# First tile's norm, transposes, first query weights and first keys of the expert stage issued inside the mixer stage

## The diff under test

Inside the mixer stage, once tile 0 of x is complete, ScalarE squares it and takes the root, VectorE scales the modulation row and writes the normalised tile between its additions for tile 0 and tile 1, and TensorE transposes it behind the last output product into two banks that attention has left; ScalarE copies it out. SyncE loads the first head's query weights (1 MB) once the second modulation no longer needs that memory, and half of the keys (512 KB, heads 0 to 3) at the start of the mixer stage, ahead of the mixer's own weights; the row g1 moves by 1024 columns to make room. The expert stage of layer 0 drops these steps and raises the semaphores directly; it still squares and roots tile 1, and loads the other half of the keys.

```diff
--- before.py
+++ after.py
@@ -329,7 +329,7 @@
         uT = m.sb("uT", [P, GROUPS, CTX])
         vv = rows[:].rearrange("p (t c) -> p t c", c=AW)
         vS = m.sb("vS", [P, NT, NKV * HD])
-        g1 = early.space[:, 2 * DC * D : 2 * DC * D + D]
+        g1 = early.space[:, 2 * DC * D + D :]
         once = early.hTn[:].rearrange("p b c t -> p (b c t)")
         sq, qraw = (once[:, n * 2 * HT : (n + 1) * 2 * HT].rearrange("p (b t) -> p b t", b=2) for n in range(2))
         stdq = m.sb("stdq", [P, 2, HT])
@@ -373,6 +373,8 @@
         bias1_in, part_done, mod_added, mod_stored = (
             m.sem(x) for x in ("bias1_in", "part_done", "mod_added", "mod_stored")
         )
+        n2_sq, n2_root, n2_ready, n2_turned = (m.sem(x) for x in ("n2_sq", "n2_root", "n2_ready", "n2_turned"))
+        n2_T = MM[:, 0:2, :].rearrange("p a b -> p (a b)")
         y_ready, y_done, dve_step, act_step = m.sem("y_ready"), m.sem("y_done"), m.sem("dve_step"), m.sem("act_step")
 
 
@@ -388,6 +390,7 @@
             @block.sync
             def _(sp):
                 norm.load(nc, sp, io, mod_dram, 0)
+                sp.dma_start(early.keys0, io["keysT"][0][:, 0:HEADS, :]).then_inc(early.k0_in, 16)
                 w = io["ab_w_in"][0].rearrange("(c p) n -> p c n", p=P)
                 sp.dma_start(WA[:], w[:, :, 0:D]).then_inc(wa_in, 16)
                 sp.dma_start(WB[:], w[:, :, D : 2 * D]).then_inc(wb_in, 16)
@@ -423,6 +426,9 @@
                 for n in range(2, NPART):
                     sp.wait_ge(part_done, n - 1)
                     load_part(n)
+                sp.wait_ge(part_done, NPART)
+                src = io["peer_wqT"][0, 0].rearrange("p (c n) -> p c n", c=DC)
+                sp.dma_start(early.wq0, src).then_inc(early.q0_in, 16)
                 sp.wait_ge(mod_added, COLS * TURNS)
                 o = mod_dram[:, 1].rearrange("s j d -> s (j d)").rearrange("s (t c n) -> c s t n", c=COLS, n=CW)
                 for c in range(COLS):
@@ -502,6 +508,19 @@
                             probT[par][:, 0 : nk // P, :].rearrange("p (a k) q -> p a k q", k=k3),
                             MM[:, 0 : nk // P // k3, 0 : k3 * P].rearrange("p a (k q) -> p a k q", q=P),
                         ).then_inc(pt_ready, 1)
+                act.wait_ge(y_done, 2)
+                junk = attn[:, 0:2, :].rearrange("p a b -> p (a b)")[:, 0:D]
+                nc.scalar.activation(junk, X[:, 0, :], ACT.Square, accum_out=early.root0[:, 0:1]).then_inc(n2_sq, 1)
+                act.wait_ge(n2_sq, 1)
+                nc.scalar.activation(
+                    early.root0[:, 1:2], early.root0[:, 0:1], ACT.Sqrt, bias=eps[:, 0:1], scale=1.0 / D
+                ).then_inc(n2_root, 1)
+                act.wait_ge(n2_turned, 1)
+                for q in range(2):
+                    nc.scalar.copy(
+                        early.hTn[:, 0, 4 * q : 4 * q + 4, :],
+                        n2_T[:, 512 * q : 512 * q + 512].rearrange("p (c q) -> p c q", c=4),
+                    )
 
             @block.vector
             def _(dve):
@@ -619,6 +638,21 @@
                         )
                     )
                     nc.vector.tensor_tensor(X[:, t, cols], X[:, t, cols], tmp, ALU.add).then_inc(y_done, 1)
+                    if n == 1:
+                        gain, A, B = (rows[:, i * D : (i + 1) * D] for i in range(3))
+                        dve.wait_ge(rows_in, 48)
+                        st.then(
+                            nc.vector.scalar_tensor_tensor(out=A, in0=A, scalar=1.0, in1=gain, op0=ALU.add, op1=ALU.mult)
+                        )
+                        dve.wait_ge(n2_root, 1)
+                        st.then(nc.vector.reciprocal(early.root0[:, 1:2], early.root0[:, 1:2]))
+                        row = early.h[:, 0, :]
+                        st.then(
+                            nc.vector.scalar_tensor_tensor(
+                                out=row, in0=X[:, 0, :], scalar=early.root0[:, 1:2], in1=A, op0=ALU.mult, op1=ALU.mult
+                            )
+                        )
+                        nc.vector.tensor_tensor(row, row, B, ALU.add).then_inc(n2_ready, 1)
 
             @block.tensor
             def _(pe):
@@ -766,6 +800,10 @@
                             start=(k == 0), stop=(k == DC - 1),
                         )
                     ins.then_inc(y_ready, 1)
+                pe.wait_ge(n2_ready, 1)
+                for k in range(DC):
+                    ins = nc.tensor.transpose(n2_T[:, k * P : (k + 1) * P], early.h[:, 0, k * P : (k + 1) * P], ident[:])
+                ins.then_inc(n2_turned, 1)
 
 
 
@@ -784,6 +822,10 @@
         self.space = m.sb("space", [P, 2 * KEYS * HEADS * (DC + 1)])
         self.h, self.hTn, self.EW = m.sb("h", [P, 2, D]), m.sb("hTn", [P, 2, DC, P]), m.sb("EW", [P, 2, DC, P])
         half = 2 * KEYS * HEADS * DC // 4
+        self.root0 = m.sb("root0", [P, 2])
+        self.wq0 = self.space[:, 0 : 2 * KEYS * DC].rearrange("p (c n) -> p c n", c=DC)
+        self.keys0 = self.space[:, 4 * half : 4 * half + HEADS * KEYS].rearrange("p (s n) -> p s n", n=KEYS)
+        self.q0_in, self.k0_in = m.sem("q0_in"), m.sem("k0_in")
         self.Wo = [
             self.space[:, (2 + h) * half : (3 + h) * half].rearrange("p (k n) -> p k n", k=DC) for h in range(2)
         ]
@@ -1011,8 +1053,11 @@
                         src = io["peer_wqT"][layer, hd].rearrange("p (c n) -> p c n", c=DC)
                         sp.dma_start(wq[:, hd, :, :], src).then_inc(wq_in[hd], 16)
 
-                load_queries([0])
-                sp.dma_start(keys[:], io["keysT"][layer]).then_inc(keys_in, 16)
+                if early is None:
+                    load_queries([0])
+                    sp.dma_start(keys[:], io["keysT"][layer]).then_inc(keys_in, 16)
+                else:
+                    sp.dma_start(keys[:, HEADS:, :], io["keysT"][layer][:, HEADS:, :]).then_inc(keys_in, 16)
                 sp.dma_start(iota[:], io["iota"]).then_inc(keys_in, 16)
                 if early is None:
                     load_queries(range(1, HEADS))
@@ -1082,7 +1127,11 @@
                         rstd[:, a:b], ss[:, a:b], ACT.Sqrt, bias=eps[:, 0:1], scale=1.0 / D
                     ).then_inc(std_ready, 1)
 
-                for a, b in ((0, 1), (1, M if early is None else 2)):
+                if early is not None:
+                    act.sem_inc(hT_ready, 2)
+                    act.sem_inc(sq_done, 1)
+                    act.sem_inc(std_ready, 1)
+                for a, b in ((0, 1), (1, M)) if early is None else ((1, 2),):
                     for t in range(a, b):
                         square(t, UV[:, t % RING, 0:D])
                     root(a, b)
@@ -1220,7 +1269,8 @@
 
                 if early is not None:
                     est = Steps(act, eact_step)
-                copy_hT(0)
+                if early is None:
+                    copy_hT(0)
                 copy_query(0)
                 copy_scores(0)
                 if early is None:
@@ -1440,11 +1490,14 @@
                             st.then(nc.vector.tensor_tensor_scan(h_, a_, u_, 0.0, ALU.mult, ALU.add))
                             nc.vector.tensor_copy(early.hend[:, d, b : b + 1], h_[:, CTX - 1 : CTX]).then_inc(escanned, 1)
 
-                dve.wait_ge(rows_in, 48)
-                scale_row()
-                dve.wait_ge(std_ready, 1)
-                st.then(nc.vector.reciprocal(rstd[:, 0:1], rstd[:, 0:1]))
-                normalise(0)
+                if early is None:
+                    dve.wait_ge(rows_in, 48)
+                    scale_row()
+                    dve.wait_ge(std_ready, 1)
+                    st.then(nc.vector.reciprocal(rstd[:, 0:1], rstd[:, 0:1]))
+                    normalise(0)
+                else:
+                    dve.sem_inc(h_ready, 1)
                 b = M if early is None else 2
                 dve.wait_ge(std_ready, 2)
                 st.then(nc.vector.reciprocal(rstd[:, 1:b], rstd[:, 1:b]))
@@ -1520,7 +1573,7 @@
                 def query(j, hd):
                     c = turn_of[j, hd]
                     pe.wait_ge(hT_ready, 2 * j + 2)
-                    pe.wait_ge(wq_in[hd], 16)
+                    pe.wait_ge(early.q0_in if early is not None and hd == 0 else wq_in[hd], 16)
                     if c >= 2:
                         pe.wait_ge(q_copied, c - 1)
                     for s in range(2):
@@ -1605,7 +1658,11 @@
                                 )
                             ins.then_inc(eri_ready, 1)
 
-                transpose_h(0)
+                if early is None:
+                    transpose_h(0)
+                else:
+                    pe.sem_inc(tr_ready, 1)
+                    pe.wait_ge(early.k0_in, 16)
                 query(0, 0)
                 pe.wait_ge(keys_in, 32)
                 score(0, 0)
```

## The computation

```
x = x + g1 * y                       # y: output projection of the mixer
x = x + g2 * peer_ffn(modulate(rmsnorm(x, norm2_g[layer]), sh2, sc2), ...)

def peer_ffn(h, wq, keys, u_tab, v_tab):       # per block of 128 tokens
    q = (tb @ wq).reshape(128, 8, 2, 128)      # 8 heads, two halves
    s = einsum('thsd,hskd->thsk', q, keys)
    v_half, i_half = top_k(s, 16)              # per half
    cand = v_half[..., 0, :, None] + v_half[..., 1, None, :]
    top_s, pos = top_k(cand, 16)               # 16 experts per token and head
    gate = softmax(top_s)
    ue, ve = take(u_tab, eidx), take(v_tab, eidx)
    act = gelu(einsum('td,ted->te', tb, ue)) * gate
    return einsum('te,ted->td', act, ve)
```

## Baseline

| what | value |
|---|---|
| time, median of 3 | 4050.48 us (4047.55 to 4052.79) |
| the profiled execution's own time | 4054.9 us |
| its span in the profile | 4053.1 us |
| granted TensorE clock, mean | 0.845 |
| busy: TensorE, VectorE, ScalarE, GpSimd | 69%, 64%, 32%, 37% |
| gathers' DMA queue, share of 16 engines | 80.3% |
| first gather issued | 478.8 us |
| last context output product read by VectorE | 451.4 us |
| granted clock 405 to 451 / 451 to 459 / 459 to 462.5 / 479 to 506 us | 1.00 / 0.82 / 0.50 / 0.73 |

### One profiled run, no edit

One profiled execution on the slowest core, in us unless ns is written; L12 is line 12 of the kernel. 1 busy time (PEld: TensorE's weight loads), 2 busy tenths in 40 slices (PEclk: granted clock), 3 DMA queues, 4 the chain that ended last, 5 costly groups with the idle time before them and its releaser, 6 DMA issues. The chain is left out here.

```text
span 4053.1 us, 45648 instructions
## 1 busy us (share of the span) xinstructions
PE 2780.4 (69%) x15856; PEld 1155.5 (29%) x15856; DVE 2599.9 (64%) x5962; ACT 1288.9 (32%) x4067; POOL 1508.7 (37%) x1284
## 2 busy tenths in 40 slices
PE   2998796767566666666678866876666666665554
PEld 0565332323222222223222323543322222221111
DVE  1155467787667676768756644647887667666444
ACT  1122124433222232232436522713333222222222
POOL 0000134454444444444444441004454444444443
PEclk7998898898888788788899987987888788878777
DMA  8116599999999999999999996329999999999998
GB/s 338 72 64 214 193 400 414 416 407 417 421 418 419 416 410 421 420 410 413 421 420 388 413 421 264 121 104 411 415 418 406 419 419 411 419 417 417 419 419 343
DMA packets 219927, 1475.91 MB, mean 364 GB/s; under 512 B 29136, under 2 KB 29392, under 8 KB 51760
## 3 DMA queue, kind: packets, MB, share of 16 engines
q0 software_dynamic: 184320, 1342.26, 80.3%
q1 hardware_dynamic: 35376, 130.73, 8.5%
HBM read 1470.70 MB, written 2.20 MB: 363 GB/s over the span
## 5 line engine op out<-in xcount | busy, mean ns | idle before, releaser
L1068 POOL DMA_INDIRECT peer_UV<-in_peer_uv,peer_experts x1280 | 1508.5, 1179 | 2513.6 <-PE peer_psY L1632 1650.9
L1632 PE MATMUL peer_psY<-peer_UV,peer_diag 64*64 64x512 f32 x10240 | 1648.7, 765 | 1101.1 <-ACT peer_diag L1131 1066.2
L1464 DVE CUSTOM_DVE_ANT_0 peer_UV<-peer_UV,early_h 128x1024 f32<-128x1024 f32 x768 | 937.6, 1223 | 567.0 <-DMA peer_UV<-in_peer_uv,peer_experts 565.6
L1632 PEld LDWEIGHTS peer_psY<-peer_UV,peer_diag 64*64 64x64 f32 x10240 | 381.9, 157 | 2170.3 <-ACT peer_diag L1131 1709.4
L1464 DVE CUSTOM_DVE_ANT_0 peer_UV<-peer_UV,peer_h 128x1024 f32<-128x1024 f32 x512 | 625.8, 1224 | 404.7 <-DMA peer_UV<-in_peer_uv,peer_experts 403.4
L1113 ACT ACTIVATE peer_act_out<-peer_dots 128x2 f32<-128x2 f32 x640 | 130.3, 204 | 2013.1 <-DVE peer_dots L1464 2012.7
L1131 ACT ACTIVATE peer_diag<-all_fold,peer_wgt 128x64 f32<-128x64 f32 x1280 | 375.3, 340 | 21.5
L1121 ACT ACTIVATE peer_wgt<-peer_act_out,peer_gate 128x1 f32<-128x1 f32 x1280 | 307.1, 287 | 22.0
L1528 PEld LDWEIGHTS peer_psq<-early_hTn,early_space 128*128 128x128 f32 x1536 | 184.8, 200 | 54.9 <-issue 51.7
L1528 PE MATMUL peer_psq<-early_hTn,early_space 128*128 128x128 f32 x1536 | 193.5, 286 | 1.2 <-ACT early_hTn L1093 1.2
L1585 PE MATMUL peer_psA<-early_space,early_EW 128*128 128x512 f32 (+1 forms) x320 | 141.8, 547 | 0.0
(11 more groups left out here) (250 smaller groups left out, 2366.2 us busy)
## 6 DMA issues: line engine op xcount, KB each, us to landing
mod_W<-in_mod_wT SPq DMA_DIRECT2D x12, 2048.0 KB, 23.5
early_space<-in_mod_wT SPq DMA_DIRECT2D x48, 512.0 KB, 6.0
peer_UV<-in_peer_uv,peer_experts POOLq DMA_INDIRECT x1280, 11.1
early_EW<-in_rg_w_inT SPq DMA_DIRECT2D x20, 512.0 KB, 7.9
early_space<-in_rg_w_inT SPq DMA_DIRECT2D x20, 512.0 KB, 3.4
early_space<-in_ab_w_in SPq DMA_DIRECT2D x2, 4096.0 KB, 23.0
early_space<-in_peer_wqT SPq DMA_DIRECT2D x8, 1024.0 KB, 11.9
peer_wq<-in_peer_wqT SPq DMA_DIRECT2D x8, 1024.0 KB, 13.7
```

Of the source, the lines that this page charges most:

```text
L1068: pool.indirect_dma_start(UV[:, g % RING, :], None, uv_tab, bass.IndirectOffsetOnAxis(ap=experts[:, j % 2, s : s + 1], axis=0)).then_inc(u ...
L1464: nc.vector.tensor_tensor_reduce(UV[:, r, 0:D], UV[:, r, 0:D], h[:, j % 2, :], 1.0, 0.0, ALU.mult, ALU.add, dots[:, g % DOTS : g % DOTS + ...
L1632: ins = nc.tensor.matmul(psY[held, i, :], diag[rows, g % DIAGS, :], UV[rows, g % RING, D + PART * c : D + PART * c + PART], start=(hd == 0 ...
```

## Forecast, written ahead of the run

Bound by a serial chain up to the first gather, then near-full DMA engines: 7.9 us from the earlier query plus 1.9 us from full clock make 9.8, less 0.3 for contention; predicted 4041.0 us, range 4035 to 4048.

## Timing with the edit

The kernel needs nearly the same time, 0.18% less.

| kernel | time, median (lowest to highest) | ratio to before, 95% interval | in us of the kernel before |
|---|---|---|---|
| before | 4047.81 us (4037.37 to 4053.38, 22 runs) | | |
| with the change | 4041.04 us (4033.90 to 4046.77, 22 runs) | 0.9982, 0.9976 to 0.9988 | 7.3 less, 4.9 to 9.7 |

The change makes the kernel faster by 0.18%. Both kernels vary by 13 to 16 us from run to run, so the interval is 4.8 us wide, two thirds of the gain, and the 7.3 us come from the ratio (the two medians themselves lie 6.8 us apart). The three runs of before that stood ahead of the prediction had a median of 4050.48; all 22 have 4047.81.

A forecast was written before the change was run, and what follows sets the result against it.

The forecast's parts named there:

- a serial chain pulled forward: Into the expert stage: nothing is gathered until the first experts are chosen, so the first query's gain should reach the end.
- the query starts 7.9 us earlier: Opening of the expert stage: first query starts at about 454.7 instead of 462.55, at once after the stage opens.
- takes 1.9 us less: First query: TensorE pauses some 2 us instead of 8, keeps full clock; about 3.7 us instead of 5.6.
- 0.3 us are lost again: First gathers: they meet the last small loads, which no longer have idle queues to themselves; 0.3 us taken off.
- The steps beneath the output products: Mixer's end: tile 0's norm chain costs little there, ready near 445, long before the products end at 451.2.
- What stays behind them: After the output products: eight transposes, 1.09 us, and copies, 1.07 us; stage opens near 454.5 instead of 453.7.
- The second half of the keys: Opening of the expert stage: this load should land just in time; coming late was part of a less rare shortfall.
- The keys ahead of the mixer's weights: Mixer's start: 512 KB delay the weights about 1.3 us, free because they landed 2.9 us before the first projection.
- a query at half clock: First query: staying at half clock, with keys coming late, gives 4043 to 4046 us, inside 0.2%; within 0.2% given 0.36.
- The way to a slower kernel: Stretch after 506 us: TensorE's clock falls from 0.98 to 0.73, stretching it 35 us, about 4076 us; slower given 0.04.

## Review

### Why the prediction was right, and where it was lucky

The prediction was a serial chain pulled forward: the query starts 7.9 us earlier and takes 1.9 us less, 0.3 us are lost again, 4041.0 us. The time is 4041.04. From the last product's addition, the query starts 7.95 us earlier and takes 1.81 us less.

**The main cause.** The kernel is faster because tile 0's norm chain and the first query weights no longer stand between the mixer's last product and the first query: the first gather goes out 9.2 us earlier, at 469.7 instead of 478.8 us, and the stages behind it pass a shift on whole. The first is in the two traces. The second was measured: with tile 0's eight transposes repeated 136 times in the changed kernel, so that the first gather came 107.2 us later than before, the kernel took 109.8 us more (102.4 to 116.7). That a shift as small as 9 us passes whole is taken from this larger one; the timing alone is too coarse for it.

**Both parts are needed.** Ahead of the first query stood two waits, one beneath the other: the norm chain of tile 0, 8.8 us from the opening, and the weights, which land 4.9 us after they are issued.

| from the last product's addition to the first gather | us | against before |
|---|---|---|
| before | 27.5 | |
| early loads only | 27.5 | 0.0 |
| early norm only | 24.1 | -3.3 |
| before, TensorE kept busy | 24.8 | -2.7 |
| the whole change, full clock | 17.7 | -9.8 |
| the whole change, half clock | 19.4 | -8.1 |

Each row is one execution, but for the whole change at full clock: there three have the same 17.7 us. The loads alone hide nothing, since the norm chain covers them. The norm alone uncovers the load: TensorE then idles 7.1 us, until the weights land, and runs the query at half clock (5.55 us). Together they give far more than their sum.

**The steps beneath the output products cost nothing.** It was said that the norm would be ready near 445 us, long before the products end. It was, at 445.3. VectorE began to read the first of the four output products 0.6 us later than before (431.4 against 430.8), and the last also 0.6 us later, so the steps between them took nothing from the products.

**What stays behind them was sized right.** Forecast were 1.09 us of transposes and 1.07 of copies, and an opening 0.8 us later. They took 1.04 and 1.07 us, and the opening moved by 0.5 us relative to the last product (2.9 us after it instead of 2.4). The second half of the keys, forecast to land just in time, did: the first scores start 0.55 us after the query, as before (0.56).

**The keys ahead of the mixer's weights are free, as said.** The weights landed at 106.6 us (88.4 + 18.2) instead of 105.2. The first projection, at 108.3, still waited 1.16 us for ScalarE's copies and not for them.

**The clock was counted in full, and it is not certain.** The forecast had TensorE at full speed after a pause of about 2 us, worth 1.9 us in the first query; a query at half clock was named only as a possible shortfall, outside the sum. That the clock has this price is shown: before, with TensorE kept busy by transposes that nothing needs, the query took 3.84 us instead of 5.62. But after the change's pause of 2.4 us the query ran at 2.4 GHz in three executions (3.81 us) and at 1.2 GHz for most of it in one (5.44 us), and at 1.2 GHz for most of it also in both kernels with repeated transposes (5.3 and 5.4 us). In those two, 30 and 119 us of transposes stood ahead of the pause; whether that made the fall more likely was not tested. The four executions average 9.3 us at the first gather, not 9.8. The Trainium skill (TensorE: Matmul & The Clock Gate, Part 1) says of the slow matmuls at the start of a kernel that their number is "run-variable: the window is free-running", so that the same kernel shows different numbers of them. The traces here show a like variation behind a pause inside the kernel, with 3.81 and 5.44 us for the same instructions.

**The loss of 0.3 us to contention could not be seen.** The first gathers do overlap the small loads, and in the first pair of traces the first dot product starts 6.3 us after the first gather instead of 5.7. The first weighted sum, however, starts 11.4 us after it in both (490.2 - 478.8 and 481.0 - 469.7). In the three further executions of the change it starts 11.3, 11.5 and 11.9 us after it, so a loss of 0.3 us is smaller than what one kernel varies by.

**The way to a slower kernel did not come up.** It was that the clock of the stretch after 506 us might fall. It is 0.98 in both.

**Where the forecast was lucky.** Its 4041.0 was 9.5 us below a median of three runs, 4050.48. Over 22 runs the kernel before takes 4047.81 us, and the timed gain is 7.3 us (4.9 to 9.7); 9.5 us less than the 4047.81 would have been 4038.3. So the time came out within 0.04 us because a baseline 2.7 us too high met a forecast gain of 9.5 us, 2.7 us above the 6.8 us between the two medians. That closeness is luck: the forecast gain was 30% above the timed 7.3 us, though inside its interval. The forecast also gave 0.60 to a gain of over 0.2% and 0.36 to one within it; the measured 0.18% (0.12 to 0.24) falls in the second, and its interval reaches into the first. The traced gain of 8.1 to 9.8 us lies in the timed interval but for its upper end; whether the last 2 us between them are scatter was not settled by a timing that sharp. What speaks for scatter: from the first gather to the end of the span the ten profiled executions take 3567.8 to 3578.0 us (before 3574.3, the change 3574.1, 3573.3, 3570.3 and 3572.1, the three kernels with only one part of the change or a busy TensorE 3567.8 to 3570.8, and those with the repeated transposes 3570.1 and 3578.0), with no order by how early the first gather is.

### What to carry to other kernels

Where two stages meet, write down everything that stands ahead of the first unit of the stage's bounding work (here the first gather), with the time at which each is ready; the gain of moving one of them is only the distance to the next, and nothing for the one already hidden. Move the compute chain and its load together, into work that leaves the needed engines idle. Judge a gain of 0.2% by a length inside the trace that spans the changed part, since the time of a kernel with a 13 us spread needs dozens of runs to show it, and test apart, with a large known shift, that such a length counts whole at the end.

### What the runs showed of the hardware

- A pause of TensorE of 2.4 us, with full-clock work ahead of it, was followed by a fall of its clock in three of seven executions. In the six with the early norm and loads the query of 32 matmuls behind it took 3.81, 3.81, 3.81 against 5.44, 5.44 and 5.29 us; in the seventh, the kernel before with 40 extra transposes, the clock stayed at 1.00 after 2.45 us. In one the fall came only 1.0 to 1.4 us into the query. Each fallen clock was back at 1.00 before the query ended. In the kernel before it was still at 1.00 from 453.2 to 456 us, 2 to 5 us after the last product, and at 0.54 over 456 to 457 us; kept busy, it stayed at 1.00.
- Transposes back to back at full clock took 0.110 us each in a row of 272 (29.9 us) and 0.109 in a row of 1,088 (118.9 us), less than the 0.13 that a group of eight shows; the estimate of 34.3 us for 33 more groups, from the eight, was a fifth too long (28.8 us).
- The second query now waits 2.95 us for its weights and runs at half clock for most of it (5.44 us instead of 3.74). It ends at 468.6 us and its result is copied only at 481.1 us, so this costs nothing: a wait that a change creates off the chain. In the three further executions it waits 2.8 to 5.0 us and ends over 9 us ahead of its copy.
